# Gate products of four merge groups computed in the differential attention, with the tanh applied by ScalarE

### What is the reference?

```python
def hybrid_mixer(u, ...):
    (dq, dk, dv, nq, kc_, vc_, ks_, vs_, kw_, vw_, ngate, mgate) = jnp.split(u @ w_in, split_at, axis=-1)
    # mgate, 2 x 1024 wide: the gate products
    y_a = differential_attention(dq, dk, dv, lam)          # 4 heads, causal, two softmaxes a head
    y_a = rms_norm(y_a, diff_subln_g) * (1.0 - lam_init)
    y_a = y_a.reshape(B, S, A_WIDTH) @ w_branch_a
    ...
    o_c, o_s, o_w = nsa_attention(nq, k_cmp, v_cmp, k_sel, v_sel, k_win, v_win)
    y_b = g[:, :, 0] * o_c + g[:, :, 1] * o_s + g[:, :, 2] * o_w
    y_b = y_b.reshape(B, S, B_WIDTH) @ w_branch_b
    mg = jax.nn.sigmoid(mgate.astype(jnp.float32)).reshape(B, S, 2, D_MODEL).astype(u.dtype)
    return (mg[:, :, 0] * y_a + mg[:, :, 1] * y_b) @ w_out

def reference(...):
    u = rms_norm(h, attn_norm_g)
    h = h + hybrid_mixer(u, ...)
    h = h + swiglu(rms_norm(h, ffn_norm_g), w_gate, w_up, w_down)
    return rms_norm(h, final_norm_g)
```

### What does the change do?

The gate products of groups 0, 1, 2 and 7 (`EARLY`) are computed in the differential attention. 64 units of eight matmuls are spread over its batches from batch 14 on, into banks 6 and 7 in turn; ScalarE reads each out with Tanh into a float32 buffer, which goes to a scratch tensor `gt_s` in HBM (256 KB a unit). The scores and the transposes of that stage use pairs 0 and 1 alone. The gate weights and the normed input of the four groups are loaded into SBUF for it. In the merge these groups have no gate matmuls and no Tanh: each channel block loads its gates (512 KB) into the place of the gate weights, and 256 KB of branch weights; their branch products use banks 6 and 7 in turn. `merge_plan` gives their branch products twice the share of slots. The loads of the feed-forward part that stood six slots into the tail now follow the last weight load.

```diff
@@ -169,6 +169,23 @@
     return steps, items, spos, ypos, batch, cbatch
 
 
+EARLY = (0, 1, 2, 7)
+
+
+def gate_plan(nbatch):
+
+    units = [(dc, i, gi) for dc in range(8) for i in range(2) for gi in range(len(EARLY))]
+    first, width = 14, nbatch - 10 - 14
+    at = {}
+    end = []
+    for j in range(8 * len(units)):
+        b = first + j * width // (8 * len(units))
+        at.setdefault(b, []).append((j // 8, j % 8))
+        if j % 8 == 7:
+            end.append(b)
+    return units, at, end
+
+
 def front_diff_stage(c):
 
     sem = c.sem
@@ -218,6 +235,9 @@
     hbase, hstep = 118400 // 2, 17280 // 2
     qkT_all = c.arena[:, hbase:hbase + 4 * hstep].rearrange("p (h x) -> p h x", h=4)[:, :, 0:2 * SEQ].rearrange("p h (s q) -> p h s q", s=2)
     qkTs = [qkT_all[:, hd] for hd in range(4)]
+    nbatch = max(max(batch) + 1, (ni + 1) // 2)
+    gunits, gmm_at, gend = gate_plan(nbatch)
+    ngu = len(gunits)
     cf = Carver(c.arena, c.arena_b, mark)
     pbuf = [cf.t(BF16, 1024) for _ in range(NP)]
     ev = [cf.t(F32, 2, 258) for _ in range(3)]
@@ -228,6 +248,10 @@
     yj = [cf.t(F32, 2, 128) for _ in range(2)]
     yan = [cf.t(BF16, 2, 128) for _ in range(8)]
     yst = [cf.t(BF16, 1024) for _ in range(2)]
+    gx = [cf.t(BF16, 8, 512) for _ in EARLY]
+    gw = [cf.t(BF16, 16, 128) for _ in range(2)]
+    gst = [cf.t(F32, 512) for _ in range(2)]
+    assert cf.off <= 115712
 
     pos_ld = sem("pos_ld")
     lam_ld = sem("lam_ld")
...
@@ -306,6 +335,9 @@
             n += 1
         s += 1
     yc_at = {ypos[y] + 1: y for y in ypos}
+    gc_at = {2 * gend[u] + 2: u for u in range(ngu)}
+    gw_at = {2 * gend[8 * (dc - 1) - 1] + 2: dc for dc in range(2, 8)}
+    assert len(gc_at) == ngu
     for y in sorted(ypos):
         if part_of[4 * y + 3, 3] >= ypos[y]:
             assert False
@@ -341,8 +373,19 @@
                 wait_pos(h, qt_pe, r - 3)
                 h.tensor_tensor(out=tok[r % 4], in0=ra[r % 2], in1=rb[r % 2], op=ALU.add).then_inc(add_p, 1)
         h.wait_ge(tri_ld, 16)
+
+        def load_gw(dc):
+            h.dma_start(out=gw[dc % 2], in_=c.wmg_d[dc, :, 0:16, :]).then_inc(gw_ld[dc % 2], 16)
+
+        h.wait_ge(qt_pe, len(ropes))
+        h.wait_ge(sq_a, NT)
+        load_gw(0)
+        load_gw(1)
         qm = qg = qn = qc = 0
         for n in range(nslots):
+            if n in gw_at:
+                h.wait_ge(gu_pe, 8 * (gw_at[n] - 1))
+                load_gw(gw_at[n])
             if n % 10 == 1:
                 h.wait_ge(ex_a, max([e + 1 for e in range(ns) if spos[e] <= n - 1], default=0))
                 if n > spos[2 * nh] + 8 and qn < 4:
...
@@ -416,9 +460,19 @@
         h.dma_start(out=c.gffn_b[:], in_=c.ffn_g_d.partition_broadcast(128)).then_inc(gff_ld, 16)
         h.wait_ge(xTn_st[0], 16 * (NG // 2))
         h.wait_ge(xTn_st[1], 16 * (NG // 2))
-        for y in range(nk // 4 - 1):
-            h.wait_ge(yc_v, y + 1)
-            store_ya(h, y)
+        h.wait_ge(pj_pe, nu)
+        h.wait_ge(add_p, len(ropes))
+        for gi, G in enumerate(EARLY):
+            h.dma_start(out=gx[gi], in_=c.xTn_s[G]).then_inc(gx_ld[gi], 16)
+        for n in range(nslots):
+            if n in yc_at:
+                h.wait_ge(yc_v, yc_at[n] + 1)
+                store_ya(h, yc_at[n])
+            if n in gc_at:
+                u = gc_at[n]
+                dc, i, gi = gunits[u]
+                h.wait_ge(gc_a, u + 1)
+                h.dma_start(out=c.gt_s[gi, dc, :, i], in_=gst[u % 2]).then_inc(gt_st[u % 2], 16)
 
     def tensor(h):
         h.wait_ge(idb_ld, 16)
@@ -466,10 +520,10 @@
         for m in range(ns):
             pvs.setdefault(batch[m], []).append(m)
         seen = 0
-        for b in range(max(max(batch) + 1, (ni + 1) // 2)):
+        for b in range(nbatch):
             for i in range(2 * b, min(2 * b + 2, ni)):
-                if i >= 3:
-                    kind, x = items[i - 3]
+                if i >= 2:
+                    kind, x = items[i - 2]
                     if kind == "s":
                         h.wait_ge(ex_a, x + 1)
                         seen = x + 1
@@ -479,7 +533,7 @@
                 if kind != "s":
                     continue
                 hd, ch, p = steps[x]
-                B = pr((0, 1, 3)[i % 3])
+                B = pr(i % 2)
                 qkT = qkTs[hd]
                 for kk in range(2):
                     kt = 2 * p + kk
...
@@ -521,6 +575,17 @@
                                            dv_all[:, hd, 2 * p + kk, 0:129], start=(p == 0 and kk == 0 and qs == 0), stop=p == ch and kk == 1,
                                            skip_group_check=True)
                 ins.then_inc(pv_pe, 1)
+            for u, k in gmm_at.get(b, []):
+                dc, i, gi = gunits[u]
+                if k == 0:
+                    if i == 0 and gi == 0:
+                        h.wait_ge(gw_ld[dc % 2], 16 * (dc // 2 + 1))
+                    if dc == 0 and i == 0:
+                        h.wait_ge(gx_ld[gi], 16)
+                    wait_pos(h, gc_a, u - 1)
+                ins = h.matmul(bk(6 + u % 2), gw[dc % 2][:, 8 * i + k, :], gx[gi][:, k, :], start=k == 0, stop=k == 7, skip_group_check=True)
+                if k == 7:
+                    ins.then_inc(gu_pe, 1)
 
     def scalar(h):
 
@@ -570,12 +635,19 @@
             if n in (13, 37, 61):
                 sines((n + 11) // 24)
         h.activation(out=lam_s[:, 2:4], in_=lam_s[:, 0:2], func=AF.Exp)._wait_ge(lam_v, 1).then_inc(lam_a, 1)
+        slot = 0
         for n in range(ns):
             hd, ch, p = steps[n]
+            while slot <= spos[n]:
+                if slot in gc_at:
+                    u = gc_at[slot]
+                    wait_pos(h, gt_st[u % 2], 16 * (u // 2))
+                    h.activation(out=gst[u % 2], in_=bk(6 + u % 2), func=AF.Tanh, scale=0.5)._wait_ge(gu_pe, u + 1).then_inc(gc_a, 1)
+                slot += 1
             if n >= NP:
                 h.wait_ge(pv_pe, n - NP + 1)
             w = 512 if p < ch else 384
-            src = pr((0, 1, 3)[spos[n] % 3])
+            src = pr(spos[n] % 2)
             h.activation(out=pbuf[n % NP].rearrange("p (s q) -> p s q", s=2)[:, :, 0:w], in_=src.rearrange("p (s q) -> p s q", s=2)[:, :, 0:w],
                          func=AF.Exp, scale=0.125)._wait_ge(qk_pe, n + 1).then_inc(ex_a, 1)
 
...
@@ -793,8 +865,11 @@
                             in1=qb[b].rearrange("p (g j x) -> p g j x", g=2, j=4), op=ALU.add).then_inc(nq_p, 1)
 
     def sync(h):
+        h.wait_ge(c.dgu_pe, c.ngu)
         for g in range(2):
             h.dma_start(out=xg[g], in_=c.xTn_s[g]).then_inc(xg_ld[g], 16)
+        h.wait_ge(c.dgt_st[0], 16 * (c.ngu // 2))
+        h.wait_ge(c.dgt_st[1], 16 * (c.ngu // 2))
         h.wait_ge(c.dyc_v, ny)
         c.store_ya(h, ny - 1)
         for g in range(1, NG + 1):
...
@@ -1251,7 +1329,8 @@
         atoms = []
         for dc in range(8):
             for i in range(2):
-                atoms += [("g", G, dc, i, q, 4) for q in range(4)]
+                if G not in EARLY:
+                    atoms += [("g", G, dc, i, q, 4) for q in range(4)]
                 atoms += [("y", G, dc, i, q, 2) for q in range(2)]
         for qs in range(4):
             for n2 in range(2):
@@ -1260,7 +1339,7 @@
                 atoms.append(("t", G, qs - 2, 0, 0, 1))
         w = b - 8 - a
         low = a
-        size = [6 if at[0] == "t" else 2 for at in atoms]
+        size = [6 if at[0] == "t" else 4 if at[0] == "y" and G in EARLY else 2 for at in atoms]
         for x, at in enumerate(atoms):
             if at[0] == "y" and at[3] == 1:
                 low = info[G]["yb1"] + 2
@@ -1268,6 +1347,8 @@
             if at[0] == "o":
                 info[G].setdefault("mo", n)
             pe.setdefault(n, []).append(at)
+            if at[0] == "y" and at[4] == 0 and G in EARLY:
+                done.setdefault(n, []).append(("g",) + at[1:4])
             if at[4] == at[5] - 1:
                 done.setdefault(n + 1, []).append(at[:4])
         pe.setdefault(b - 5, []).append(("t", G, 2, 0, 0, 1))
@@ -1303,6 +1384,7 @@
     ybT = cv.t(BF16, 4, 512)
     Wo = cv.t(BF16, 8, D)
     wm = [cv.t(BF16, 24, 128) for _ in range(2)]
+    gpre = [w[:, 0:16, :].rearrange("p a b -> p (a b)").bitcast(F32).rearrange("p (a b) -> p a b", a=2) for w in wm]
     xg = cv.t(BF16, 8, 512)
     yag = cv.t(BF16, 4, 512)
     xt = [cv.t(F32, D) for _ in range(3)]
...
@@ -1455,26 +1539,28 @@
             h.dma_start(out=xt[t % 3], in_=c.x_d[t * 128:(t + 1) * 128, :]).then_inc(xt_ld[t % 3], 16)
 
         def load_wm(n):
+            G, dc = divmod(n, 8)
             wait_pos(h, y_pe, 2 * (n - 1))
-            h.dma_start(out=wm[n % 2], in_=c.wm_s[n % 8]).then_inc(wm_ld[n % 2], 16)
+            wait_pos(h, mul_v, 2 * (n - 1))
+            if G in EARLY:
+                h.dma_start(out=gpre[n % 2], in_=c.gt_s[EARLY.index(G), dc]).then_inc(wm_ld[n % 2], 16)
+            else:
```

(65 more changed lines are left out.)

### Where does the old version spend its time?

One profiled execution on the slowest core, in us unless ns is written; L12 is line 12 of the kernel. 1 busy time (PEld: TensorE's weight loads), 2 busy tenths in 40 slices (PEclk: granted clock), 3 DMA queues, 4 the chain that ended last, 5 costly groups with the idle time before them and its releaser, 6 DMA issues.

```text
span 2990.7 us, 63006 instructions; the slowest of 8 cores (2978.4 to 2990.7 us)
## 1 busy us (share of the span) xinstructions
PE 2778.7 (93%) x23526; PEld 1543.3 (52%) x23526; DVE 1353.0 (45%) x3547; ACT 1647.0 (55%) x2130; POOL 633.6 (21%) x986
## 2 busy tenths in 40 slices
PE   6998999889996899999999999989999999999997
PEld 3556666666555455555555555544444444444443
DVE  6664444445985776555554443233222222222222
ACT  4649999998665566677778898941110110110110
POOL 5651111112223443333322222010000000000000
PEclk9999999999998899999999999999999999999998
DMA  7425434131223244534332222245453353453441
GB/s 177 138 85 79 76 69 71 29 66 43 78 71 102 63 135 112 161 114 126 112 97 89 89 76 93 86 163 198 155 183 134 134 183 127 141 175 128 141 151 60
DMA packets 95334, 336.92 MB, mean 113 GB/s; under 512 B 16481, under 2 KB 26978, under 8 KB 89570
## 3 DMA queue, kind: packets, MB, share of 16 engines
q1 hardware_dynamic: 81682, 276.96, 27.7%
q0 software_dynamic: 13360, 55.94, 9.7%
HBM read 313.29 MB, written 82.31 MB: 132 GB/s over the span
## 4 chain that ended last, share of the span: by engine, by line
PE 73%; ACT 9%; DVE 8%; issue 7%; DMA 1%; POOL 1%; DVEq 0%; ACTq 0%; POOLq 0%; SPq 0%
PE pair L1870 20%; PE pair L1882 10%; ACT arena L579 7%; PE pair L1599 6%; PE pair L1559 6%; PE pair L1581 5%; PE pair L458 5%; PE pair L844 5%; PE pair L1609 3%; PE pair L1628 3%; PE pair L520 2%; PE pair L488 1%; PE pair L1554 1%; ACT arena L1664 1%; DVE arena L1713 1%
## 5 line engine op out<-in xcount | busy, mean ns | idle before, releaser
L1664 ACT ACTIVATE arena<-pair 128x1024 bf16<-128x1024 f32 (+2 forms) x744 | 735.7, 1006 | 220.7 <-PE pair L1559 115.6
L1870 PE MATMUL pair<-arena 128*128 128x512 bf16 x2816 | 610.8, 380 | 0.0
L1889 ACT ACTIVATE arena<-pair 128x512 f32<-128x512 f32 x176 | 105.1, 597 | 768.5 <-PE pair L1870 768.5
L579 ACT ACTIVATE arena<-pair 128x1024 bf16<-128x1024 f32 (+1 forms) x544 | 489.2, 1113 | 17.2 <-PE pair L488 17.0
L1870 PEld LDWEIGHTS pair<-arena 128*128 128x128 bf16 x2816 | 276.0, 98 | 333.2 <-issue 2.2
L1581 PEld LDWEIGHTS pair<-arena 128*128 128x128 bf16 x5808 | 277.6, 99 | 191.6 <-issue 75.2
L1581 PE MATMUL pair<-arena 128*128 128x65 bf16 (+1 forms) x5808 | 310.1, 197 | 48.5 <-DVE arena L1697 30.3
L1559 PE MATMUL pair<-arena 128*128 128x512 bf16 (+3 forms) x1152 | 323.2, 368 | 10.6 <-ACT arena L1664 9.4
L1904 DVE TENSOR_TENSOR arena<-arena,pair 128x512 bf16<-128x512 f32 x176 | 121.1, 688 | 466.0 <-ACT arena L1889 466.0
L1882 PE MATMUL pair<-arena 128*128 128x512 bf16 x1408 | 305.2, 379 | 0.0
L520 PE MATMUL pair<-arena 128*128 128x129 bf16 x4224 | 293.4, 221 | 11.1 <-DVE arena L670 5.0
(11 more groups left out here) (185 smaller groups left out, 3059.4 us busy)
## 6 DMA issues: line engine op xcount, KB each, us to landing
arena<-wgu_s SPq DMA_DIRECT2D x176, 512.0 KB, 4.5
arena<-wm_s SPq DMA_DIRECT2D x64, 768.0 KB, 4.4
arena<-x SPq DMA_DIRECT2D x64, 512.0 KB, 5.1
arena<-xTn_s SPq DMA_DIRECT2D x16, 1024.0 KB, 5.9
h_s<-arena SPq DMA_DIRECT2D x32, 512.0 KB, 3.5
arena<-h_s SPq DMA_DIRECT2D x32, 512.0 KB, 5.1
y<-arena POOLq DMA_DIRECT2D x32, 512.0 KB, 3.6
wgu_s<-w_gu POOLq DMA_DIRECT2D x22, 512.0 KB, 5.6
```

Source lines behind the costliest of these rows:

```text
L579: h.activation(out=pbuf[n % NP].rearrange("p (s q) -> p s q", s=2)[:, :, 0:w], in_=src.rearrange("p (s q) -> p s q", s=2)[:, :, 0:w], func ...
L1664: h.activation(out=dst, in_=src, func=AF.Exp, scale=0.125)._wait_ge(qk_pe, s["e"] + 1).then_inc(ex_a, 1)
L1870: ins = h.matmul(bk(4 + 2 * (j % 2) + i), wr[J % 4][:, i, k, :], hT[G % 2][:, :, k, :], start=k == 0, stop=k == 7, skip_group_check=True)
```

### How long did it take before?

| | |
|---|---|
| measured time, median | 2994.32 us |
| profiled execution, span of its slowest core | 2990.7 us |
| TensorE matmul busy | 2778.7 us (93%) |
| ScalarE busy | 1647.0 us (55%) |
| VectorE busy | 1353.0 us (45%) |
| GpSimd busy | 633.6 us (21%) |
| granted TensorE clock, mean | 0.98 |

### What was predicted before the run?

TensorE was taken as the higher bound in the attention, ScalarE nearly equal, and as the limit where work leaves. Attention +65, groups 0 to 2 -62, tail -15: -12 us, giving 2982 us, range 2942 to 3032.

### Faster or slower?

New time over old: 1.0256, so slower.

The changed kernel takes 1.0256 times as long as the one before (1.0234 to 1.0278): 3068.2 to 3071.4 us against 2990.3 to 2994.3, slower by about 77 us. (Times here leave out runs in which one die ran slower than the other.) The span of the profiled execution went from 2990.7 to 3069.9 us.

A forecast was written before the change was run, and what follows sets the result against it.

The forecast's parts named there:

- some waits: Differential attention: two PSUM pairs instead of three let a late Exp hold TensorE sooner; included in the 575 us stage.
- 575 us for the stage: Differential attention with the moved gate work and two score pairs: 575 us forecast, 65 more than before.
- its bound for TensorE: Differential attention: recorded 457.7 us of TensorE work plus the moved gate matmuls, 540 to 570 us.
- counter-case: ScalarE and TensorE waits add up: attention 610 us, later stage returns 50, tail 10; 3034 us, no chance of its own.
- 111 us of TensorE for 512 matmuls: Differential attention: 512 moved gate matmuls at 0.217 us each add 111 us to TensorE.
- ScalarE bound of 530 us: Differential attention: 64 added Tanh of 0.594 us, 38 us, raise ScalarE's bound to about 530 us.
- 62 us of 83: Merge of groups 0, 1 and 2: 384 dropped matmuls, 83 us, of which 62 us were counted as returned.
- the other waits: Merge slots of groups 0 to 2: masks, readouts and the two score pairs would surface, leaving 62 us of 83.
- The tail: Merge of group 7: 128 matmuls, 28 us, dropped, but 768 KB loads per channel block set the pace; 15 us gained.

### Why was the prediction wrong?

The forecast was 2982 us, 12 less than before; the kernel takes about 3070, outside the range. The main cause is that the scores of the differential attention lost one of their three PSUM pairs to the gate products. That alone, with no gate computed at all, lengthened the attention by 71.6 us (504.8 to 576.4, mean of the cores) and made the kernel 1.0229 times as long. The whole change lengthened the attention by 124.9 us.

**The lost pair was priced as "some waits".** The forecast saw that a late Exp would hold TensorE sooner, and put 575 us for the stage where its bound for TensorE was 540 to 570: at most a few tens of microseconds for the coupling. This is the step that failed. The forecast's own counter-case named it, with 610 us for the stage; the stage took 630. Before, ScalarE waited 17.0 us for scores in that stage; with two pairs and nothing else it waited 68.2, and TensorE waited 64.1 us for Exps where it had waited 23.1. TensorE issues in order, the scores of two steps and then two or three value products. With two pairs the second scores wait for the last Exp of the round before, the value products stand behind these scores, and the next scores behind those; ScalarE has only two Exps of work in hand meanwhile. With one value product moved between the two scores, still with two pairs and no gates, the attention took 538.8 us: 37.6 of the 71.6 us came back. TensorE's idle time was then 52 us of the stage, as before the change, against 94 with two pairs and the old order; so it was the old order that made it wait with two pairs. The other 34 us are nearly all busy time of TensorE, 486.9 us instead of 457.7. Its value products lasted 222 ns each as before, but overlapped less, 330.2 us in all instead of 293.4. That the loss without gates can be brought below 34 us by yet another order is neither shown nor excluded.

The Trainium skill, PSUM — Partial Sum Buffer, section Specifications (TRN2), gives 8 banks per partition of 512 float32 values each. The traces agree with it in so far as the score pairs read 1024 values each: three of them and the pair of the value products are all eight banks, so bank room for gates could only come from one of these.

**The moved work.** 111 us of TensorE for 512 matmuls was about right: with a value product between the scores in both kernels, they raised its busy time by 108.5 us. The forecast let much of this run in the time that TensorE stood idle, 52 of 510 us before. It did not: in the changed kernel TensorE's idle time in the stage is 59 of 630 us (core 1, with the gate matmuls all recorded), and its busy time of 571 us is at the upper end of what the forecast had worked out, 540 to 570. The attention took 504.8 us before, 576.4 with two pairs alone, 597.8 with the 64 gate units and their Tanhs but one matmul in eight, and 629.7 with all. So 53 us came on top of the lost pair. The shares depend on the order of the steps, since the gates fill part of the gaps that two pairs leave; gates with three pairs could not be tried for want of banks.

**The Tanh on ScalarE.** The forecast counted its 38 us into a ScalarE bound of 530 us, below TensorE's. ScalarE was busy 540 us, since the Exps took 509.9 us instead of 489.2, but it was not the limit: with VectorE copying the products out instead, the attention took 628.7 us against 629.7.

**What comes back in groups 0 to 2.** 62 us of 83 were forecast; the second attention gave 35.3 (26.9 on the slowest cores). This step was too hopeful by nearly half, though the other waits were named. In that stretch TensorE's busy time fell from 324.5 to 256.5 us, but the stretch only from 345 to 320, so its idle time rose from 20 to 64 us. Its wait for VectorE to read out a bank of the value products rose from 5.8 to 20.1 us, and 15.2 us went to the loads of gates and weights. With most of the gate loads cut to an eighth, that wait fell to 7.6 us and the stage by only 4.3, while the wait for the readouts stayed at 21.2; so the gate loads are at most a small part. The clock is another part: it was 0.94 in that stretch against 0.99, which over 320 us is, as an estimate from these two figures, at most 16 us. That fits with TensorE's busy time, which fell by 68 us where 83 us of matmuls left. That the gate products had been the filler that hid the readouts is the reading of these rows, and was not tested by a run of its own; nor was the doubled share of slots that the branch products got.

**The tail.** 15 us were forecast, 19.3 measured (17.4 on the slowest cores). The mechanism was the one named, the loads: with smaller gate loads the tail fell by another 4.9 us, so they pace part of it.

Corrected sum on the slowest cores: +121 for the attention, -27 and -17 for the merge, about +77 us. Of the error of about 88 us, 56 are in the attention and 33 in what the merge returned.

### What carries over to other kernels?

A PSUM buffer that looks spare because its producer and consumer are balanced is what keeps them balanced: before giving one away, write out in which order the producer issues and how much work the consumer has in hand at each hand-over, or time the kernel with that buffer taken away and nothing added. A stage with two engines at 96% and 90% has little room for moved work: with one value product between the two scores, 108.5 us of added matmuls still lengthened it by 80 us (538.8 to 618.9). And work that is taken out of a stage returns less than its length when it filled waits there. A stage that becomes faster by a better order may at once meet its other limit: the same reordering was worth 37.6 us without the gates and 11 with them. An order that removes waits can also cost busy time of its own, here about 30 us, so both are to be read from the trace.

### What did the runs show of the hardware?

- With two score pairs alone the granted clock of the attention was 0.96 instead of 0.99: some of the matmuls ran at 1.2 GHz, after pauses that had grown longer (TensorE's waits for VectorE's copy of a pair reached 2.7 us, 1.2 before). Over 577 us that is, as an estimate from the two shares, at most 17 us of the 71.6, a part of the loss that the waits themselves do not show. With the value product between the scores the clock was 0.99 again, so part of the 37.6 us that came back may be the clock. Busy time alone does not tell it: it was 483.3 us at 0.96 and 486.9 at 0.99. In groups 0 to 2 of the merge the clock fell likewise, from 0.99 to 0.94, when TensorE's idle time rose from 20 to 64 us. The Trainium skill, TensorE: Matmul & The Clock Gate, section HAM oscillation — how this bites in real kernels, tells of a kernel in which waits for DMA between bursts of matmuls throw the engine back to the slow clock each time. These rows agree in so far as the clock fell where the pauses grew; here most of them were waits for ScalarE and VectorE. Work that is taken away from TensorE can thus make the rest slower.

```profile
core 1: us, PE busy (x) PEld busy (x) DVE busy (x) ACT busy (x) POOL busy (x), PEclk, DMA share, GB/s
234.00:811.00 577.00, 483.33 (x6520) 335.26 (x6520) 234.41 (x965) 502.53 (x546) 82.42 (x171) 0.96 0.30 55
```

- A dense run of 512-column matmuls took 610.7 / 2816 = 0.217 us each, before and after, and the gate products woven between short groups added 108.5 / 512 = 0.212 us each. The Trainium skill, TensorE: Matmul & The Clock Gate, section Back-to-back issue gap, gives N / 2.4 + 2.5 ns for the gap of an isolated matmul, which is 216 ns for 512 columns, and about 131 ns for a sustained stream of them. The measured stream is at 217 ns: it agrees with the first figure and not with the second.
